# Expert products of a mixture-of-experts stage wait for each half of their weights by itself

### Which function is being tuned?

```python
def run(args):
    xb, e = args                      # xb: 128 x 1024 rows of one expert
    hid = jax.nn.silu(xb @ w_gate[e]) * (xb @ w_up[e])      # 1024 x 512 weights
    return hid @ w_down[e]                                  # 512 x 1024 weights

ys = lax.map(run, (xs, blk_expert)).reshape(R, D)
```

### What does the change do?

The three products of a block wait for the high half of their weights before they begin, and for the low half ahead of the last third. The first block keeps its own counter for the low half.

```diff
-def product(out, x, w, kind, half, cols=slice(None), low=None):
+def product(out, x, w, kind, half, cols=slice(None), low=None, number=None):
     ...
     for a, b in ((0, 0), (1, 0), (0, 1)):
         if low and b:
             pe.wait_ge(s["first_low"], FROM + low)
+        elif number is not None and b:
+            pe.wait_ge(lo_made[kind], FROM + number)
     ...
-    pe.wait_ge(lo_made["gate"], FROM + e)
+    pe.wait_ge(hi_made["gate"], FROM + e)
     ...
-    product(gps[:, :], x, (w_hi["gate"], w_lo["gate"]), "gate", half, low=1 if is_first(b) else None)
+    product(gps[:, :], x, (w_hi["gate"], w_lo["gate"]), "gate", half, low=1 if is_first(b) else None, number=e)
     ...
-    pe.wait_ge(lo_made["up"], FROM + e)
+    pe.wait_ge(hi_made["up"], FROM + e)
     ...
-    product(ups[:, :], x, (w_hi["up"], w_lo["up"]), "up", half, low=2 if is_first(b) else None)
+    product(ups[:, :], x, (w_hi["up"], w_lo["up"]), "up", half, low=2 if is_first(b) else None, number=e)
     ...
-        pe.wait_ge(lo_made["down"], FROM + e + 1)
+        pe.wait_ge(hi_made["down"], FROM + e + 1)
     ...
-            mm = product(yps[:, cols], (h_hi[:, :, :], h_lo[:, :, :]), (w_hi["down"], w_lo["down"]), "down", half, cols)
+            mm = product(yps[:, cols], (h_hi[:, :, :], h_lo[:, :, :]), (w_hi["down"], w_lo["down"]), "down", half, cols, number=e + 1)
```

More of the change, by code:

```diff
@@ L1742, in body @@
                     x = (x_hi[:, p], x_lo[:, p])
-                    product(gps[:, :], x, (w_hi["gate"], w_lo["gate"]), "gate", half, low=1 if is_first(b) else None).then_inc(s["g_ready"], 1)
+                    product(gps[:, :], x, (w_hi["gate"], w_lo["gate"]), "gate", half, low=1 if is_first(b) else None, number=e).then_inc(s["g_ready"], 1)
                     if not is_first(b):
@@ L1746, in body @@
                     turn(b + 1, 1 - p)
-                    pe.wait_ge(lo_made["up"], FROM + e)
+                    pe.wait_ge(hi_made["up"], FROM + e)
                     if is_first(b):
                         pe.wait_ge(K["first_hi"], FROM + 2)
-                    product(ups[:, :], x, (w_hi["up"], w_lo["up"]), "up", half, low=2 if is_first(b) else None).then_inc(s["up_ready"], 1)
+                    product(ups[:, :], x, (w_hi["up"], w_lo["up"]), "up", half, low=2 if is_first(b) else None, number=e).then_inc(s["up_ready"], 1)
                     if not is_first(b):
```

### What does the profiler show before the change?

How to read it: one execution, slowest core, us unless ns; L and a number is a source line. 1 busy time by engine, 2 the same in 40 slices (tenths; PEclk the granted TensorE clock), 3 DMA queues, 4 the chain that set the end, 5 groups by cost and what they waited for, 6 DMA issues and landing times. The chain is left out here.

```text
span 2170.1 us, 33228 instructions
## 1 busy us (share of the span) xinstructions
PE 2053.3 (95%) x10408; PEld 963.6 (44%) x10409; DVE 1277.7 (59%) x1301; ACT 823.3 (38%) x1007; POOL 371.2 (17%) x376
## 2 busy tenths in 40 slices
PE   6999999999989999999999899948999999999997
PEld 2554454444433333333333455534445444444543
DVE  4974434410049899898988556665444544366562
ACT  3544323311145555555555322223333333355351
POOL 1000110000016324431452000001111211111212
PEclk9999999999999999999999999958999999999999
DMA  7322222151162444324430353317564846488863
GB/s 283 98 69 88 87 53 97 58 142 49 50 171 60 108 99 119 73 71 96 117 116 2 102 191 111 112 43 280 151 196 114 258 139 192 116 279 276 278 212 68
DMA packets 135312, 283.47 MB, mean 131 GB/s; under 512 B 12523, under 2 KB 45299, under 8 KB 135094
## 3 DMA queue, kind: packets, MB, share of 16 engines
q1 hardware_dynamic: 117520, 230.20, 33.3%
q0 software_dynamic: 12048, 43.60, 8.6%
q10 hardware_dynamic: 5654, 8.47, 1.1%
HBM read 218.93 MB, written 63.31 MB: 130 GB/s over the span
## 5 line engine op out<-in xcount | busy, mean ns | idle before, releaser
L1098 ACT ACTIVATE prob<-ring 128x1024 f32<-128x1024 f32 (+1 forms) x320 | 272.6, 894 | 195.0 <-PE ring L1028 178.1
L1145 DVE TENSOR_TENSOR den<-den,prob 128x1024 f32<-128x1024 f32 (+3 forms) x256 | 324.6, 1268 | 35.0 <-ACT prob L1098 15.1
L1042 PE MATMUL ops<-prob,v 128*64 128x512 f32 (+3 forms) x1280 | 271.8, 544 | 10.2 <-ACT prob L1098 9.2
L1785 ACT ACTIVATE act_g<-gps 128x512 f32<-128x512 f32 x40 | 23.9, 598 | 417.1 <-PE gps L1730 417.0
L1730 PE MATMUL gps<-o_hi,x_hi 128*128 x640 | 154.3, 385 | 10.6 <-DVE o_hi L1808 8.0
L1730 PE MATMUL ups<-o_lo,x_hi 128*128 x640 | 151.2, 379 | 0.0
L1698 POOL DMA_INDIRECT out_dram<-ys,idx_to x39 | 62.6, 1605 | 514.2 <-DVE ys L1841 430.5
L1042 PEld LDWEIGHTS ops<-prob,v 128*64 128x64 f32 x1280 | 77.2, 136 | 142.4 <-issue 84.5
L516 PE MATMUL acc<-w_hi,u_hi 128*128 128x512 f16 x512 | 122.8, 383 | 1.9 <-ACT u_hi L388 1.1
L516 PE MATMUL acc<-w_hi,u_lo 128*128 128x512 f16 x512 | 121.0, 379 | 0.0
L516 PE MATMUL acc<-w_lo,u_hi 128*128 128x512 f16 x512 | 120.9, 379 | 0.0
(11 more groups left out here) (323 smaller groups left out, 3490.8 us busy)
## 6 DMA issues: line engine op xcount, KB each, us to landing
t_hi<-in_moe_w_gate_dram SPq DMA_DIRECT2D x16, 2048.0 KB, 9.3
t_lo<-in_moe_w_up_dram SPq DMA_DIRECT2D x16, 2048.0 KB, 14.5
down_stage<-in_moe_w_down_dram SPq DMA_DIRECT2D x16, 2048.0 KB, 7.7
ada_rows<-in_ada_w_dram SPq DMA_DIRECT2D x64, 256.0 KB, 2.7
w_stage<-in_fox_w_in_dram SPq DMA_DIRECT2D x12, 1024.0 KB, 7.3
vt<-in_x_dram SPq DMA_DIRECT2D x16, 512.0 KB, 4.8
s_v<-vt ACTq DMA_DIRECT2D x32, 256.0 KB, 2.0
v<-s_v SPq DMA_DIRECT2D x8, 1024.0 KB, 12.1
```

What stands on the lines that cost most here:

```text
L1042: mm = nc.tensor.matmul(ops[c % 2][rows, w0:CH], v[sl][:, j, rows], prob[i % NPROB][:, a, w0:CH], start=(j == 0), stop=(i == last_of[c]), ...
L1098: nc.scalar.activation(prob[n % NPROB][:, :, w0:CH], ring[r % NRING][:, :, w0:CH], ACT.Exp).then_inc(exp_done, 1)
L1145: nc.vector.tensor_tensor(d, d, pr, ALU.add).then_inc(den_step, 1)
```

### How fast was the old version?

| what | us |
|---|---|
| median of 3 runs (2175.11 to 2183.39) | 2177.31 |
| the profiled execution: its own time | 2172.22 |
| its span | 2170.1 |
| TensorE busy, whole span | 2053.3 (95%) |
| TensorE busy, window of 680 us from 1477 to 2157 (40 windows of 17 us) | 666.22 |
| TensorE busy in the windows 1494 to 1511, 1885 to 1902, 1936 to 1953 | 13.11, 13.02, 12.78 |
| granted TensorE clock, mean of the span | 0.973 |
| granted clock in 1936 to 1953, in 1953 to 1970, in 1970 to 1987 | 1.00, 0.90, 1.00 |

### Faster or slower?

About level: a run takes 0.18% less time than it did.

| | kernel before | with the change |
|---|---|---|
| median, 15 runs each, us | 2177.35 (2173.49 to 2183.39) | 2172.2 (2168.37 to 2179.03) |
| ratio of the runs, 95% interval | | 0.9982 (0.9974 to 0.999) |
| profiled execution: time, span, us | 2172.22, 2170.1 | 2168.37, 2166.5 |
| from the gate product at 1505 us to the last scaled output, us | 651.62 | 648.11 |

The medians lie 5.15 us apart and the ratio makes it about 4 us, clear of zero and small. Both profiled executions were fast ones for their kernel: 2172.22 us is under all 15 runs of the kernel before, and 2168.37 us is the fastest of the 15 with the change. The last line is the expert stage behind its start: 1505.30 to 2156.92 before, 1504.79 to 2152.90 after. It holds 3.51 of the 3.6 us between the two spans.

What follows compares the result with a forecast made beforehand. TensorE was taken to bound the expert stage. Of 7.4 us local gain, 0 stays from the first gate wait and 1 to 2 us from the second, extra waits nearly free: 2175.5 us, range 2169 to 2182 us.

Steps and rivals of the forecast that it cites:

- TensorE is the bound, and only two gate products wait for a low half: Expert stage: TensorE busy 666.22 of 680 us, standing before a gate product for its low half just twice, 8.0 us together.
- TensorE comes out 3.7 us earlier at each place: At both gate waits: 3.45 us of matmuls run inside the 3.98 us wait, 0.3 us remains; 7.4 us local gain.
- The extra waits in the middle of products are nearly free: Inside the products, four extra waits in each of about 40 blocks: taken as nearly free.
- The way to a slower kernel: Each mid-product wait holds back the next weight load, some 0.05 us (a guess), 156 times: 8 us, ending at 2184 us.
- The gain of the first place is lost in full: After the first gate wait: TensorE, 3.7 us ahead, waits about 3.7 us more before the down product; 0 stays.
- Most of the gain is given back: Behind both gate waits: of 7.4 us local gain only 0 plus 1 to 2 us stays, 0.1%.
- 1 to 2 us stay from the second place, with the help of the clock: After the second gate wait: clock at 0.90 for 17 us, about 1.5 us of slack; 1 to 2 us stays.
- The forecast time: Whole kernel: 2175.5 us, range 2169 to 2182 us; chance 0.92 of staying within 0.5%.

### Why was the prediction right, and where a step of it was not?

**The main cause of the outcome.** In the kernel before TensorE stands 3.98 us before each of two gate products, at whose weights' low half VectorE is still at work. Beginning with the high half fills these stands: what waits is the last third, 0.43 us. That is a local gain of 3.55 us twice. The kernel gets 4 us (ratio 0.9982, interval 0.9974 to 0.999) and not 7, because stands come back elsewhere: TensorE, now ahead, stands 4.09 us before turns of x, for gathered rows that come late, and 0.88 us before down products, where the kernel before has 0.56 us together. In the profiled runs all stands behind 1505 us sum to 8.52 us before and 5.83 after. With both of the new waits lightened (half of the up load, and the low half of down made in four instructions) all of it is kept: 2165.28 us against 2177.43 of the kernel before with the same half load. In the traces of these two the stretch from 1505 us on shrinks by 12.27 us, 6.70 of them stands and 5.6 slow matmuls behind the stands.

**TensorE is the bound, and only two gate products wait for a low half.** Right. With the new waits in the gate product alone the kernel took 2171.79 us, ratio 0.9974 (0.9963 to 0.9986). With them in up and down alone it took 2175.41, ratio 0.9998 (0.9989 to 1.0007).

**TensorE comes out 3.7 us earlier at each place.** Right in kind: the last third came 3.56 us earlier at the first place, and 5.24 at the second, 1.7 of them by the clock. 0.43 us of waiting is left where 0.3 was worked out.

**The extra waits in the middle of products are nearly free.** Right. A block takes 16.85 us with and without them, and the kernel that has them in up and down alone, where they win nothing, is not slower. The way to a slower kernel, 0.05 us for each such wait, falls.

**The gain of the first place is lost in full, before the down product, behind VectorE and the up load, which an earlier gate product doesn't move.** This is the step that failed, by its size and by the way. The lead from the first place was 1.25 us when the down product had begun, not 0, and the rest was lost in two portions. 1.86 us went before the turn of x, which the prediction did not see at all: TensorE, and with it ScalarE's cast, was earlier, so VectorE's 4.43 us instruction on the down weights began just as GpSimd was copying two single columns ahead of a gather, the copies took 4.64 us instead of 0.44, and the rows of x came late. Only 0.45 us more went before the down product. The term that was wrong is the up load, taken over from the kernel before with its 14.46 us: it took 13.20. These 1.26 us are what stayed of the lead, as the low half of up and of the hidden tile, for which the down product waits, were made that much earlier. Across the kernels its length goes with the time from its issue to that of the gather: 4.9 us and 14.46 before, 6.9 us and 13.95 (14.48 at the second place) with the low half of down made in four instructions, 9.1 us and 13.20 after the change. The reason may be that the late gather leaves the DMA engines to the load for longer. This is argued from these times and not isolated.

**Most of the gain is given back.** Right, though less firmly than forecast: in the traces 8.80 us were won at the two places and 5.50 lost again behind them. When the gather was freed of its hold-up (down's low half in four instructions, 2177.16 us, ratio 0.9996, interval 0.9987 to 1.0006), the stands before the turns of x vanished and the down products waited 3.21 and 3.89 us: the whole gain was gone, as was forecast for the first place. When instead half of the up load was left out (one run, 2172.85 us), the down products' stands went and those before the turns stayed, 2.30 and 2.06 us. Two waits, one behind the other, cap the lead, and it shrinks to what the tighter one allows.

**1 to 2 us stay from the second place, with the help of the clock.** Right in kind, a little low: the lead grew by 2.26 us there at the end (4.02 less 1.76), and the clock's part was 1.7 of the 5.24 us won. So the profiled stage gained 3.51 us where 1.8 were forecast: 1.25 from the first place, put at nothing, and 2.26 from the second. The clock's part rested on a single profiled run, which was a mild case. Behind the six stands of 3.98 us in three profiled kernels (the kernel before, the one with the new waits in up and down alone, the kernel before with half of the up load) the granted clock fell five times; the one exception is the first stand of the kernel before. In the latter two the new starts and the slow matmuls behind them cost 5.5 and 5.6 us, against 2.1 in the kernel before. So the clock probably favours the change by more than 1.7 us in a usual run. The runs point the same way and don't isolate it: the granted clock of the whole span is 0.970 in the mean of 23 runs of the kernel before and 0.972 in that of the 15 with the change.

**The forecast time.** The time of 2172.2 us lies within the range of 2169 to 2182 us. That says little of the steps: the range is 13 us wide and would also have held a kernel with no gain at all, and the gain, about 4 us by the ratio, was twice the 1.8 us forecast.

### What carries over to other kernels?

Where an engine comes out of a wait earlier, follow it past the next two or three meetings with the others, and ask at each what was already close: here a wait of 0.32 us in the kernel before marked a limit that, once the gather was free, made TensorE wait 3.21 us, where 3.35 had been won at the gate. Durations of loads and small copies are not constants that can be carried over from the old trace when their neighbours move. Removing one of two waits in a row can lose time, as with the four short instructions (ratio 0.9996 where the change alone had 0.9982), and only removing both showed what the change can give.

### What did the runs show of the hardware?

A GpSimd copy of 128x1 elements took 4.64 us while VectorE ran an instruction with two SBUF inputs of 128x4096 f32 for 4.43 us, and both ended together (1908.78 and 1908.76; at the second place a copy took 4.39 us and both ended within 0.05 us); cut into four pieces of about 1.1 us the same work let the two copies go after 1.45 and 2.46 us. The issue of a gather was held up in the same way, 4.92 us instead of 1.00 with the new waits in the gate product alone, and 4.85 us at the start of the stage in the kernel before (from 1467.97 us, under an instruction of VectorE of 4.42 us from 1467.57). By the Trainium skill, GPSIMD Engine Reference, section Specifications, GpSimd's SBUF interfaces are shared with VectorE and contended by VectorE instructions with two SBUF inputs; by that rule the copies here would be delayed, and the traces agree, with the size of one whole VectorE instruction.

The clock fell after stands of TensorE, not reliably. It fell after 5 of 6 stands of 3.98 us, after 3.21, 3.89 and 4.16, and with the change and half of the up load after 2.30 and 2.06 us; it did not after 1.69 and 2.23 us with the change alone, nor after any stand of 1.11 us or less. In the windows that stand at 0.80 to 0.82 the first eight matmuls of the gate product took 3.59 us instead of 1.89, about half the pace, which is the lower of the two levels, 1.2 of 2.4 GHz; the figure of a window is the mean of both levels.
